# A transformer kernel whose 31-tap convolution is redistributed over the engines

## The edit

VectorE makes the taps of all four blocks, first those of blocks 0 and 1, then those of 2 and 3; ScalarE's scaled copies and GpSimd's additions are gone. The calls that place taps are given new counts, and twelve taps stand ahead of the second half of zc. The four group products, with ScalarE's and VectorE's work on them, stand after four gate halves and not after eight. In the head pipeline the probabilities are turned three steps after the heads' first stage and not two, with a third buffer for the scores and twelve steps for eleven; one gate half fewer stands behind. The second latent product keeps its order of matmuls with signals per half.

```diff
-        S = [up_wsum[:, 384 * i:384 * i + 384] for i in range(2)]
+        S = [up_wsum[:, 0:384], up_wsum[:, 384:768], tmp.rearrange("p s n -> p (s n)")[:, 0:384]]
-        def conv_pace():
-            return [(q, w) for w in range(31) for q in range(2)], list(range(31))
+        def conv_taps():
+            return [(b, w) for j in range(2) for w in range(31) for b in (2 * j, 2 * j + 1)]
...
 # TensorE
-            for _ in range(8):
+            for _ in range(4):
                 gate_half()
             for g in range(4):
                 b = bank("poolw", g)
                 need.wait_ge(*pool.at("pooled", g))
                 ins = mm(b[:, 0:256], P("pool_w", 128 * g, 128 * g + 128), pooled[g][:, 16:272], True, True)
                 ins.then_inc(*pe.up(("bank", ("poolw", g))))
+            for _ in range(4):
+                gate_half()
             project("pool_proj_2", ...)
...
-            for step in range(11):
-                for back, stage in ((3, values), (2, turn_p), (1, scores), (0, turn_qk)):
+            for step in range(12):
+                for back, stage in ((4, values), (3, turn_p), (1, scores), (0, turn_qk)):
...
             b = bank("mean")
             need.wait_ge(*pool.at("ones"))
-            need.wait_ge(*dve.at("tap", 1, 30))
-            need.wait_ge(*pool.at("taps", 30))
             for k in range(4):
+                need.wait_ge(*dve.at("tap", k, 30))
                 ins = mm(b[:, 0:256], ones, ca[:, k, :], k == 0, k == 3)
...
             mm(b[:, 0:256], ones, dg, True, True).then_inc(*pe.up(("bank", ("rstd",))))
-            gate_half()
             gate_half()
...
 # ScalarE: its conv_some and all calls of it are gone
-                        for b in (2, 3):
-                            ins = copy(o[:, 256 * b - 512:256 * b - 256], zc[:, b, tap:tap + 256], scale=dwt[:, b, tap:tap + 1])
-                    ins.then_inc(*act.up(("tap", tap)))
...
 # VectorE
+                if j == 0:          # behind zc of blocks 0 and 1
+                    conv_some(12)
             for i in range(2):
                 w.tile()
                 conv_some(6)
             w.rows(1)
-            conv_some(8)
+            conv_some(6)
...
-            for _ in range(8):
+            for _ in range(4):
                 gate_half()
-                conv_some(3)
+                conv_some(5)
             for g in range(4):
                 rest(mlo[:, g, :], place["poolw", g][:, 0:256], mhi[:, g, :], ("poolhi", g), ...)
-            conv_some(2)
+            for _ in range(4):
+                gate_half()
+                conv_some(4)
+            conv_some(4)
             for i in range(2):
                 w.tile()
                 for j in (2 * i, 2 * i + 1):
...
-                    conv_some(1)
+                    conv_some(3)
             def scores(h):
-                i = h % 2
+                i = h % 3
                 need.wait_ge(*pe.at("bank", ("scores", h)))
-                need.wait_ge(*pe.at("bank", ("pT", h - 2) if h > 1 else ("poolw", 3)))
+                need.wait_ge(*pe.at("bank", ("pT", h - 3) if h > 2 else ("poolw", 3)))
+                need.wait_ge(*pool.at("rope", 1))
...
-            for step in range(11):
+            for step in range(12):
                 if 0 <= step - 1 < 8:
                     scores(step - 1)
                 gate_half()
-                conv_some(3)
+                conv_some(4)
             conv_some(1000)
...
 # GpSimd
-            def conv_tap(tap):
-                need.wait_ge(*act.at("tap", tap))
-                if tap > 1:
-                    need.wait_ge(*pool.at("taps", tap - 1))
-                e.tensor_tensor(ca[:, 2:4, :], ca[:, 2:4, :], blocks(cp[tap % 2], 256), ALU.add).then_inc(*pool.up(("taps", tap)))
-            for tap in range(1, 31):
-                conv_tap(tap)
...
+            e.memset(ones, 1.0 / 512).then_inc(*pool.up(("ones",)))     # now ahead of the rotary embedding
```

More of the change, by code:

```diff
@@ L419, in program @@
         more = arena.take(2 * T)
-        cp = [tmp.rearrange("p s n -> p (s n)"), more]
         qf = arena.take(2 * 768).rearrange("p (t h n) -> p t h n", t=2, h=8)
@@ L846, in tensor @@
                             lambda k: need.wait_ge(*dve.at("latT", 1, 1)), [[("uq", i), w.used()]] if t else ())
-            big_rows("ukv", "w_ukv_2", 1, hhi[:, 0, :, :], hlo[:, 0, :, :], lambda j, k: need.wait_ge(*dve.at("latT", 1, 1)))
+            y = [bank("y", "ukv", j) for j in range(4)]
+            w = Tile("w_ukv_2")
+            for t in range(2):
+                rows_of(w, t, hhi[:, 0, :, :], hlo[:, 0, :, :], 0, [(y[2 * t + i][:, :], 512 * i, 512 * i + 512) for i in range(2)], True, True,
+                        lambda k: need.wait_ge(*dve.at("latT", 1, 1)), [[("y", "ukv", t, 0)], [("y", "ukv", t, 1)] + ([w.used()] if t else [])])
             gate = {"n": 0}
@@ L901, in turn_p @@
                 for n in range(3):
-                    ins = tr(b[:, 128 * n:128 * n + 128], S[h % 2][:, 128 * n:128 * n + 128], 128)
+                    ins = tr(b[:, 128 * n:128 * n + 128], S[h % 3][:, 128 * n:128 * n + 128], 128)
                 ins.then_inc(*pe.up(("bank", ("pT", h))))
@@ L1473, in scores @@
                 for t, (c0, c1) in enumerate(halves):
-                    ins = e.activation(S[h % 2][:, c0:c1], S[h % 2][:, c0:c1], ACT.Exp, bias=mx_s[:, 2 * h + t:2 * h + t + 1],
+                    ins = e.activation(S[h % 3][:, c0:c1], S[h % 3][:, c0:c1], ACT.Exp, bias=mx_s[:, 2 * h + t:2 * h + t + 1],
                                        accum_out=sm_s[:, 2 * h + t:2 * h + t + 1])
@@ L1481, in turn_p @@
                 from_bank(("pT", h), pTb[h % 2], lambda b: b[:, 0:384], ("pT", h))
-            for step in range(11):
-                for back, stage in ((2, turn_p), (1, scores), (0, turn_qk)):
+            for step in range(12):
+                for back, stage in ((3, turn_p), (1, scores), (0, turn_qk)):
                     if 0 <= step - back < 8:
@@ L1487, in scalar @@
                 gate_half()
-                conv_some(2)
-            conv_some(1000)
             need.wait_ge(*dve.at("centred"))
@@ L2018, in vector @@
                          P(g, k, k + 1)).then_inc(*dve.up(("latT", i, k), took(("latentT", i, k))))
[L2019 to L2028, removed]
+            taps = conv_taps()
             def conv_some(n):
@@ L2040, in conv_some @@
                     ins.then_inc(*dve.up(("tap", b, tap)))
+            for j in range(2):
+                w.tile()
+                w.tile()
+                need.wait_ge(*act.at("sg", j))
+                need.wait_ge(*pe.at("bank", ("glu", 0, j)))
+                need.wait_ge(*pool.at("zc"))
+                e.tensor_tensor(zc[:, 2 * j:2 * j + 2, 30:286], blocks(sg, 256), blocks(place["glu", 0, j][:, :], 256),
+                                ALU.mult).then_inc(*dve.up(("zc", j), took(("glu", 0, j))))
+                if j == 0:
+                    conv_some(12)
             for i in range(2):
```

## What the kernel has to compute

```python
def mixer_sublayer(h, ...):
    proj = jnp.matmul(h, w_in)
    u_pool, u_conv, c_q, c_kv, k_r, g_logits = jnp.split(proj, IN_SPLITS, axis=-1)
    gates = jax.nn.sigmoid(g_logits.reshape(B, S, N_BRANCH, D) + b_gate)
    y_pool = jnp.matmul(pool_mixer(u_pool, pool_w, pool_scale), pool_proj)
    y_conv = jnp.matmul(conv_module(u_conv, ...), conv_proj)
    y_mla = jnp.matmul(mla(c_q, c_kv, k_r, cos, sin, ...), mla_proj)
    merged = gates[:, :, 0] * y_pool + gates[:, :, 1] * y_conv + gates[:, :, 2] * y_mla
    return jnp.matmul(merged, w_out)

def pool_mixer(u, w_grp, scale):
    ...   # means over windows of 2, 4, 8, 16, minus u
    mixed = jnp.einsum('bsgc,gcd->bsgd', mixed.reshape(B, S, 4, 128), w_grp)   # group products
    return mixed.reshape(B, S, C) * scale

def conv_module(u2, dw, db, g, b):          # 512 channels, 31 taps
    a, gate = jnp.split(u2, 2, axis=-1)
    z = a * jax.nn.sigmoid(gate)
    z = lax.conv_general_dilated(z, dw[:, None, :], padding=[(30, 0)], ...) + db
    return jax.nn.silu(layer_norm_2(z, g, b))
```

## Baseline

| | |
|---|---|
| median of 3 runs | 1627.28 us (1624.58 to 1629.85) |
| profiled execution | 1629.45 us, span 1627.7 us |
| granted TensorE clock, mean | 0.984 |
| busy share PE, DVE, ACT, POOL | 96%, 65%, 53%, 9% |
| chain that ended last | PE 85%, DVE 9%, ACT 3% |
| VectorE taps (L2038) between 1050 and 1215 us | 60 recorded, 39.9 us |
| GpSimd additions (L2449) in the same stretch | 30, 45.3 us |
| ScalarE scaled copies of taps (L1128) in the same stretch | 60, 26.0 us |
| GpSimd busy in 1092.8 to 1104.8 us | 0.00 us |

### One profiled run, no edit

The page is one execution under the profiler, slowest core; times in us unless marked ns, Lnnn a source line. Parts: engine busy times, 40 slices in busy tenths (PEclk is TensorE's granted clock), DMA queues, the critical chain, the costliest instruction groups (busy, mean ns, idle before and its releaser), DMA issues.

```text
span 1627.7 us, 24341 instructions
## 1 busy us (share of the span) xinstructions
PE 1558.7 (96%) x10238; PEld 1432.5 (88%) x10238; DVE 1061.5 (65%) x1320; ACT 862.6 (53%) x1172; POOL 146.9 (9%) x167
## 2 busy tenths in 40 slices
PE   7999999999999999999999999898699989999996
PEld 7999999899999999989979999798699778888885
DVE  5455566655546545555775454759756878989997
ACT  5344354444444444356544444447476657777774
POOL 0000000000000000001410000046342230000000
PEclk9999999999999999999999999899799999999998
DMA  9555454555555555442456455345334559998992
GB/s 377 187 187 192 162 190 164 198 216 191 182 182 195 194 181 182 143 138 105 146 208 229 181 184 176 111 165 183 109 105 169 204 218 340 368 361 327 365 360 112
DMA packets 48068, 333.15 MB, mean 205 GB/s; under 512 B 5712, under 2 KB 5840, under 8 KB 10192
## 3 DMA queue, kind: packets, MB, share of 16 engines
q1 hardware_dynamic: 46496, 321.43, 54.3%
q0 software_dynamic: 1456, 10.09, 1.5%
HBM read 330.45 MB, written 1.05 MB: 204 GB/s over the span
## 4 chain that ended last, share of the span: by engine, by line
PE 85%; DVE 9%; ACT 3%; issue 1%; DMA 0%; POOL 0%; SPq 0%; DVEq 0%; ACTq 0%
PE psw L505 55%; PE psy L505 28%; DVE wlo L1648 4%; DVE kT L2038 2%; PE psw L508 2%; ACT whi L1128 1%; DVE xlo L1657 0%; DMA raw<-in_ws 0%; ACT xhi L1128 0%; ACT ar L1128 0%; DVE x L1725 0%; POOL rstd L2341 0%; DVE x L1738 0%; DVE gsel L2214 0%; ACT gb L1217 0%
## 5 line engine op out<-in xcount | busy, mean ns | idle before, releaser
L1648 DVE TENSOR_TENSOR wlo<-raw,whi 128x1024 fp32r<-128x1024 f32 (+2 forms) x552 | 644.4, 1212 | 320.0 <-ACT whi L1128 318.8
L1128 ACT ACTIVATE whi<-raw 128x1024 fp32r<-128x1024 f32 (+2 forms) x552 | 540.6, 1030 | 425.4 <-PE psw L505 279.3
L505 PE MATMUL psw<-xhi,whi 128*128 128x256 f32 (+2 forms) x1928 | 552.1, 286 | 13.9 <-DVE wlo L1648 9.2
L505 PE MATMUL psw<-xlo,whi 128*128 128x256 f32 (+2 forms) x1928 | 548.4, 284 | 0.0
L505 PE MATMUL psw<-xhi,wlo 128*128 128x256 f32 (+2 forms) x1928 | 548.3, 284 | 0.0
L505 PEld LDWEIGHTS psw<-xhi,whi 128*128 128x128 f32 (+2 forms) x1928 | 367.0, 190 | 18.8 <-DVE wlo L1648 9.2
L505 PEld LDWEIGHTS psw<-xlo,whi 128*128 128x128 f32 (+2 forms) x1928 | 367.1, 190 | 2.1
L505 PEld LDWEIGHTS psw<-xhi,wlo 128*128 128x128 f32 (+2 forms) x1928 | 366.7, 190 | 0.7
L505 PE MATMUL psy<-whi,hhi 128*128 128x512 f32 x480 | 161.6, 391 | 1.7 <-ACT ar L1128 1.7
L505 PE MATMUL psy<-wlo,hhi 128*128 128x512 f32 x480 | 161.2, 390 | 0.0
L505 PE MATMUL psy<-whi,hlo 128*128 128x512 f32 x480 | 161.1, 390 | 0.0
(11 more groups left out here) (311 smaller groups left out, 1732.8 us busy)
## 6 DMA issues: line engine op xcount, KB each, us to landing
raw<-in_ws SPq DMA_DIRECT2D x252, 1024.0 KB, 4.9
ar<-in_ws SPq DMA_DIRECT2D x32, 1024.0 KB, 7.2
raw<-in_ws SPq DMA_DIRECT2D x17, 768.0 KB, 4.3
gb<-in_ln POOLq DMA_DIRECT2D x8, 1024.0 KB, 6.9
raw<-in_ws SPq DMA_DIRECT2D x4, 672.0 KB, 4.0
ar<-in_memT SPq DMA_DIRECT2D x2, 1024.0 KB, 13.0
ar<-in_xT SPq DMA_DIRECT2D x2, 512.0 KB, 5.2
raw<-in_ws SPq DMA_DIRECT2D x2, 512.0 KB, 6.6
```

What stands on the lines that cost most here:

```text
L505: return e.matmul(o, l, rr, start=start, stop=stop)
L1128: return e.activation(o, i, ACT.Copy, **k)
L1648: e.tensor_tensor(wlo[i % NS][:, c0:c1], raw_t[slot[i]][:, c0:c1], whi[i % NS][:, c0:c1].bitcast(f32), ALU.subtract).then_inc(*made.up((i, ...
```

## Forecast, written ahead of the run

VectorE was taken to bound where the change acts, with TensorE holding the chain behind: 12.8 us of wait + 2 of clock + 3 of exponential waits - 1.5 for delayed weights = 16 us, giving 1611 us, range 1605 to 1619.

## Timing with the edit

Change in run time: -0.27%.

The changed kernel takes 1623.86 us (median of 20 runs, 1621.14 to 1625.65) against 1628.21 us before, in the same runs: a ratio of 0.9973, 95% interval 0.9967 to 0.9980. That is 4.4 us or 0.27% faster, where 16 were forecast. The profiled execution has a span of 1622.7 us.

A forecast was written before the change was run, and what follows sets the result against it.

The forecast's parts named there:

- The taps' price: Taps on VectorE: with GpSimd's 30 additions gone, 124 at 0.41 us make 51 us, against 39.9 us for the present 60.
- The projection can start when the gates end, at about 1137: Pool projection: group remainders placed after two gate tiles, near 1131 us, give back 12.8 us and nearly 2 us of clock.
- VectorE starts some 5 us ahead, so TensorE isn't held: Amid the gates: a weight tile with ten taps costs VectorE 6.5 us against TensorE's 5.9 us; VectorE's lead covers it.
- 42 into the attention, where VectorE has room: Among the attention heads: 42 of the taps are placed there, as VectorE was taken to have room.
- Turning the probabilities a step later: Among the heads: removes most of the 4.1 us of waits for the exponentials, say 3 us; TensorE's work stays the same.
- The second projection's weights behind twelve taps: Second projection: its weights are delayed by the twelve taps ahead of the second zc, costing 1 to 2 us.

## Review

### Why the prediction was wrong in size

The direction was right, and the changed kernel took 1623.9 us against 1628.2, 4.4 us less, where 16 us less (1611, range 1605 to 1619) was forecast. That is a change of 0.27%, and a change within 0.3% had been given a chance of 0.05. The main cause of the small gain is that VectorE, with the taps of all four blocks, limits the whole part on its own: it is busy for 61.8 of the 65.9 us up to the first head's scores, and for 61.6 of 61.6 us once TensorE's new wait in the gates is cured; and the taps that stand among the heads then slow the pipeline there. The new wait costs 4 to 5 us on top. The gain that there is goes with the taps: up to the first scores 72 recorded ones took 32.0 us, where 51 had taken 33.9, and twelve more stand ahead of that part, mostly in time that was idle. Which of the two, the lower price or the twelve, brought how much wasn't tried apart.

**The taps' price, forecast at 0.41 us each for all: right but for twelve.** Ten took 4.05 us, where six had taken 5.48 us among GpSimd's additions. Twelve taps that run beside GpSimd's rotary embedding took 3.71 and 3.57 us for six; the low price had been read in a stretch in which GpSimd did nothing. That GpSimd's additions are enough to raise the price is shown by a run that gave it 30 spare ones that no engine waits for: ten taps took 11.86 us, and the kernel 1644.4 us. The Trainium skill, page "SBUF — State Buffer", section "Who interferes with whom", says that a VectorE instruction with two inputs in SBUF (the core's on-chip memory) contends with a GpSimd instruction that reads SBUF, and that one with at most one such input doesn't, outside the modes that use two ports. This case's traces agree: taps and weight remainders (two SBUF inputs) were stretched, while four group remainders, one of whose two inputs is in PSUM, took 1.65 us amid the same additions and 1.66 us without any.

**"The projection can start when the gates end, at about 1137", worth 12.8 us and nearly 2 us of clock: wrong.** It started at 1144.7 us, 5 us earlier than before. The step missed what else the moved products hold. They are written to the ring of four PSUM banks that the gate halves use, and the fifth gate half needs the bank of the first product. VectorE empties it when it makes the first group remainder, which stands behind 20 taps and came at 1130.1 us. So TensorE waited 6.7 us in the middle of the gates. The granted clock of the four halves behind the wait was 0.82 and they took 14.0 us; with the products in other banks the wait was gone, and they and the last of the products before them ran at a clock of 1.00 in 12.9 us. The saving on the projection's clock was thus lost at the gates. With the products back behind all gates TensorE waited 7.2 us ahead of the projection and the kernel took 1622.7 us, so moving them gave nothing.

**"VectorE starts some 5 us ahead, so TensorE isn't held": true for the weights of the gates, wrong for the part.** The account of VectorE stopped at the gates: the forecast says that VectorE bounds the part, but its sum adds up TensorE's waits alone. With the products in other banks the wait of 6.7 us went, but one of 8.1 us arose at the second head's scores, VectorE was busy for 59.3 of 59.3 us up to the first head's, and the kernel took 1619.7 us: 4.1 us came back of the some 9 us that wait and clock had cost. With the remainders moved ahead of ten taps TensorE still waited 2.7 us in the gates; the kernel took 1619.1 us and, from ScalarE's last sigmoid for the convolution's input to the first scores, the very same 61.6 us. That is VectorE's sum with this number of taps ahead of the scores, against 72.2 us in the kernel before. Even without the wait for the bank the forecast of 1611 us was out of reach.

**"42 into the attention, where VectorE has room": wrong for half of them.** VectorE had idle time there, but inside a loop: its scores release ScalarE's exponentials, behind which the rounding of the next weights stands, for which VectorE waits. Of the eight taps in two steps the four between the weight remainders and the next scores (1.67 us) lie on that loop; the other four run beside ScalarE's work and leave VectorE idle for 1.00 us. Two steps took 11.31 us with the eight and 9.83 us, TensorE's own pace, with the 42 taps left out, and the kernel 1616.2 us, 7.7 us less. That only four of eight matter is read from the rows and the source; no run left out just those. Behind the first scores the changed kernel is 1.7 us slower than before.

**Turning the probabilities a step later, forecast at 3 us: nothing.** With that part alone put back TensorE waited 5.0 us for exponentials, and the kernel took 1623.0 us, no more than the changed kernel. Two steps took 11.32 us there and 11.31 in the changed kernel: the loop's pace is the same whichever of its waits TensorE shows.

**The second projection's weights behind twelve taps, 1 to 2 us: small, as forecast.** TensorE waited 0.6 us for weights there. But the taps and the weights behind them are part of VectorE's sum.

In short: 6.4 us were won up to the first scores and 1.7 us lost behind them, 4.7 us in the two traces and 4.4 us in the medians. What stays open: how the 0.9 us by which the kernel with the head pipeline put back was faster arises, if it is more than noise (behind the first scores its trace shows 72.5 us for 73.3); and what both cures and fewer taps among the heads give together, which wasn't tried.

### What to carry to other kernels

When work is moved to an engine with free time, add up that engine's queue as far as the next place where another engine needs it, through all stages; idle time inside a loop of engines is room only where nothing on the loop stands behind the new work: of 3.3 us of taps put there half stood ahead of what ScalarE waited for, and two steps became 1.5 us longer. A product moved among others takes a buffer of their ring with it, so ask who empties that buffer and what stands ahead of the emptying. And count what an off-path engine costs its neighbours: 30 additions on GpSimd had no one waiting for them and still cost 20.5 us.

### What the runs showed of the hardware

- GpSimd's additions of 128x512 back to back stretched VectorE's multiply-add of 128x256 with two SBUF inputs from 0.405 to 1.19 us, and a subtraction of 128x1024 from about 1.18 to 2.0 us. An instruction with one of its inputs in PSUM wasn't stretched (1.65 us for four, 1.66 without the additions).
- A stop of TensorE of 6.7 us, with 1.31 us of work in 8 us, was followed by 14.0 us at a mean granted clock of 0.82, a mix of 1.2 and 2.4 GHz; the first gate half behind it ended in ScalarE's hands 5.4 us after its start, the next ones 2.88 us apart. From 1131 to 1134 us the granted clock was 0.50, and matmuls of 128x256 took 0.41 us there and 0.28 us ahead of the stop. Four halves at 2.88 us take 11.5 us, so this wait cost about 2.5 us more than its length.
- The Trainium skill, page "TensorE: Matmul & The Clock Gate", section "What's actually happening", gives 1.2 and 2.4 GHz as the gate's two states and says that its setting takes no value between them. The two durations of 0.41 and 0.28 us agree with it, and the 0.82 is a mean over the stretch.
